# The first four stages on whole float32 operands, the RMS norm taken in at PSUM, and two transfers moved

### What is the reference?

```python
def rmsnorm(x, g):
    xf = x.astype(jnp.float32)
    y = xf * lax.rsqrt(jnp.mean(xf * xf, axis=-1, keepdims=True) + RMS_EPS)
    return (y * g.astype(jnp.float32)).astype(x.dtype)

def modulate(h, shift, scale):
    return h * (1 + scale[:, None, :]) + shift[:, None, :]

def rglru_mixer(h, w_in, conv_w, conv_b, w_gates, b_gates, lru_lambda, w_out):
    B, S, _ = h.shape
    u = h @ w_in
    y_br = jax.nn.gelu(u[..., :LRU_WIDTH])
    x_br = u[..., LRU_WIDTH:]
    xp = jnp.pad(x_br, ((0, 0), (CONV_WIDTH - 1, 0), (0, 0)))
    xc = sum(xp[:, k:k + S, :] * conv_w[k] for k in range(CONV_WIDTH)) + conv_b
    xb = xc.reshape(B, S, LRU_HEADS, LRU_BLOCK)
    g = jnp.einsum('bshi,hio->bsho', xb, w_gates)
    ...
    log_a = -LRU_C * r * jax.nn.softplus(-lru_lambda.astype(jnp.float32))
    a = jnp.exp(log_a)
    mult = jnp.sqrt(-jnp.expm1(2.0 * log_a))
    b = mult * (i * xc.astype(jnp.float32))
    _, hs = lax.associative_scan(_lru_combine, (a, b), axis=1)
    return (hs.astype(h.dtype) * y_br) @ w_out

def first_block(...):
    cs = jax.nn.silu(c)
    for l in range(DEPTH):
        ...
        mod = cs @ mod_w[l] + mod_b[l]
        ...
        h = modulate(rmsnorm(x, norm_mix[l]), sh_m, sc_m)
        mix = rglru_mixer(h, ...) if l < N_A_LAYERS else moba_mixer(h, ...)
        x = x + g_m[:, None, :] * mix
        h = modulate(rmsnorm(x, norm_ffn[l]), sh_f, sc_f)
        x = x + g_f[:, None, :] * swiglu(h, ffn_w_gate[l], ffn_w_up[l], ffn_w_down[l])
    return rmsnorm(x, final_norm)
```

### Which lines change?

The weights of lru_x, lru_gates, lru_y and lru_out are multiplied whole, one float32 matmul for three, and so are their activations; these chunks have no high and low part. The input of lru_x and lru_y is x times the modulation's scale (HX), with two leading columns that carry the shift; the norm's root is multiplied in when a result leaves PSUM, and the shift is added there. The 16 first modulation tiles come ahead of all weights, in six transfers and another order. The bias rows go out one by one in ffn_up0, at its tiles 12 to 26, and consts, meta and heads in ffn_down0. The modulation tiles of q (8) and attn_out (4) are worked off elsewhere: lru_x 10 (8), lru_gates 8 (6), lru_y 6 (0), ffn_down0 20 (18); ffn_up0 keeps its 34 but none in its first 8 chunks. The recurrence beside lru_y begins once all gates are done, its square is formed by a second exponential on ScalarE, and lru_y's results are kept in YB until gelu takes them after the last exponential.

```diff
+FIRST_MODS = ((8, 4), (12, 4), (0, 4), (4, 2), (6, 1), (7, 1))
...
-    ph = [Phase("lru_x", "conv_split", 10, lead=4, mods=8, **seq), Phase("lru_gates", "gates", 10, "XC", (4,), mods=6, **seq),
-          Phase("lru_y", "act", 10, **seq),
-          Phase("lru_out", "resid", 8, "XC", (5, 5), norm="ffn0", mods=10, **seq),
-          Phase("ffn_up0", "glu", 44, lead=4, mods=34, raw=4, raw_of="ffn0", raw_rhs="RA", **seq),
-          Phase("ffn_down0", "resid", 8, "F", (8, 8, 6), norm="kv", mods=18, **seq),
+    mix = dict(raw=10, raw_of="mix0", raw_rhs="HX", plain=True, **seq)
+    ph = [Phase("lru_x", "conv_split", 10, mods=10, **mix),
+          Phase("lru_gates", "gates", 10, "XC", (4,), mods=8, plain=True, **seq),
+          Phase("lru_y", "act", 10, mods=6, **mix),
+          Phase("lru_out", "resid", 8, "XC", (5, 5), norm="ffn0", mods=10, plain=True, **seq),
+          Phase("ffn_up0", "glu", 44, lead=4, mods=34, quiet=8, raw=4, raw_of="ffn0", raw_rhs="RA", **seq),
+          Phase("ffn_down0", "resid", 8, "F", (8, 8, 6), norm="kv", mods=20, **seq),
           Phase("kv_k", "act", 4, lead=4, raw=4, raw_of="kv", raw_rhs="H", **seq),
           Phase("kv_v", "vtok", 4, raw=4, raw_of="kv", raw_rhs="H", **seq),
-          Phase("q", "act", 8, "Y", mods=8, **seq),
-          Phase("attn_out", "resid", 8, norm="ffn1", lead=4, mods=4, **seq),
+          Phase("q", "act", 8, "Y", **seq),
+          Phase("attn_out", "resid", 8, norm="ffn1", lead=4, **seq),
...
-            p.seq.append(Chunk(g, t, q, sum(p.parts[:q]), p.parts[q], q == len(p.parts) - 1, g % NS, g // NS))
-            g += 1
-
-        m = len(p.seq)
+            p.seq.append(Chunk(g, t, q, sum(p.parts[:q]), p.parts[q], q == len(p.parts) - 1, g % NS, g // NS, None if p.plain else cut))
+            g, cut = g + 1, cut + (not p.plain)
+
+        m = len(p.seq) - p.quiet
         if p.kind == "resid":
             m = [x.g for x in p.seq if x.t == 4][-1] - p.seq[0].g
-        p.mods_at = [(i + 1) * p.mods // m - i * p.mods // m if i < m else 0 for i in range(len(p.seq))]
+        p.mods_at = [0] * p.quiet + [(i + 1) * p.mods // m - i * p.mods // m if i < m else 0 for i in range(len(p.seq) - p.quiet)]
...
+            if x.cut is None:
+                return
+            eng.wait_ge(hi_ready, x.cut + 1)
...
-                sp.dma_start(MW8[:, 4 * q:4 * q + 4, :], a["mod_w"][4 * q:4 * q + 4].rearrange("u p n -> p u n"))\
-                    .then_inc(mod_first[q], 16)
+                m, n = FIRST_MODS[q]
+                sp.dma_start(MW8[:, m:m + n, :], a["mod_w"][m:m + n].rearrange("u p n -> p u n")).then_inc(mod_first[q], 16)
...
-            load_first(1)
-            load_first(2)
-            for p, x in chunks_all[:4]:
-                load(p, x)
-            load_first(3)
+            for q in range(1, len(FIRST_MODS)):
+                load_first(q)
             mods_of = [m for p in ph for m in p.mod_tiles]
-            for p, x in chunks_all[4:]:
+            for p, x in chunks_all:
...
-                if p.name == "lru_x" and x is p.seq[-1]:
+                if p.name == "ffn_up0" and x.t in range(12, 28, 2):
+
+                    h = (x.t - 12) // 2
                     sp.wait_ge(side["bias_row"], 1)
-                    sp.dma_start(bias_rows, BR[:, :].unsqueeze(1).to_broadcast([8, P, BIASW])).then_inc(side["bias_out"], 16)
-                if p.name == "ffn_up0" and x is p.seq[12]:
+                    sp.dma_start(bias_rows[h:h + 1], BR[h:h + 1, :].unsqueeze(1).to_broadcast([1, P, BIASW]))\
+                        .then_inc(side["bias_out"], 16)
+                if p.name == "ffn_down0" and x is p.seq[0]:
+
+                    sp.wait_ge(side["bias_out"], 16 * 8)
                     sp.dma_start(CS[:, :], a["consts"]).then_inc(loaded["consts"], 16)
                     sp.dma_start(X[:, :, 0:META], a["meta"]).then_inc(loaded["meta"], 16)
                     sp.dma_start(SM[0:16, EAL:EAL + 4], a["heads"]).then_inc(loaded["heads"], 16)
-                    sp.wait_ge(side["bias_out"], 16)
-
-                    sp.wait_ge(side["lru_lo"], LT)
+                if p.name == "ffn_down0" and x is p.seq[8]:
+
+                    sp.wait_ge(side["lru_y32"], LT)
                     sp.dma_start(BT[:, :, :], bass.AP(tensor=bias_rows.tensor, offset=P - 1,
                                                       ap=[[BIASW - 1, P], [P * BIASW, 8], [1, SEQ]])).then_inc(loaded["bias"], 16)
...
+            def plain(ps, x, wcol, rhs, k, off, n, first, last):
+
+                return pe.matmul(ps, raw[:, x.slot, wcol * P:(wcol + 1) * P], rhs[0][:, k, off:off + n], start=first, stop=last)
+
+            def weights(x):
+
+                if x.cut is None:
+                    pe.wait_ge(raw_ready[x.slot], 16 * (x.gen + 1))
+                else:
+                    pe.wait_ge(lo_ready, x.cut + 1)
+
             def gates(p, x):
                 s, t = p.bank[x.t], x.t
-                pe.wait_ge(lo_ready, x.g + 1)
+                weights(x)
                 pe.wait_ge(bank_free[s], p.use[t])
                 if t % 2 == 0:
-                    pe.wait_ge(sig["low"], by["lru_x"].base["low"] + t + 2)
+                    pe.wait_ge(sig["mixed"], by["lru_x"].base["mixed"] + t + 2)
                 for g in range(2):
                     for k in range(2):
-                        last = three(bank[s][:, g * SEQ:(g + 1) * SEQ], x, 2 * g + k, rhs_of["XC"],
+                        last = plain(bank[s][:, g * SEQ:(g + 1) * SEQ], x, 2 * g + k, rhs_of["XC"],
                                      2 * (t // 2) + k, 0, SEQ, k == 0, k == 1)
                 last.then_inc(chunk_done, 1)
...
+                        product = plain if p.plain else three
+                        last = product(bank[p.bank[x.t]][:, 0:p.T + more], x, k, rhs, x.at + k, off - more, p.T + more,
+                                       x.part == 0 and k == 0, x.final and k == x.kb - 1)
...
-            run("lru_x", split("mix0"))
+            run("lru_x")
             run("lru_gates")
             run("lru_y")
-            run("lru_out", (side["lru_lo"], 0))
+            run("lru_out", (side["lru_y32"], 0))
...
+                if p.name == "lru_y":
+                    cut()
+                    return
...
+                if p.kind == "conv_split":
+
+                    act.wait_ge(bank_free[s], free)
+                    act.activation(CI[:, s, 3:3 + p.T], CO[:, s, 0:p.T], ACT.Identity, bias=col(SM, shift_col[p.name] + t))\
+                        .then_inc(sig["gated"], 1)
+                    act.wait_ge(sig["gated"], p.base["gated"] + t + 1)
+                    act.activation(CO[:, s, 0:p.T], CI[:, s, 0:p.T], ACT.Identity, bias=col(PV, PCOL["lru_conv_b"] + t),
+                                   scale=col(PV, PCOL["lru_conv_w"] + t)).then_inc(side["lru_tapped"], 1)
+                    return
+                if p.kind == "conv_silu":
...
             def recurrence_beside(name):
                 def decay(t):
+
+                    if t == 0:
+                        act.wait_ge(side["gate_in"], LT)
+                    if t >= 8:
+                        act.wait_ge(side["gate_m2"], t - 7)
                     act.wait_ge(side["gate_tanh"], t + 1)
+                    act.activation(S8[:, t % 8, 0:SEQ], LA[:, t, :], ACT.Exp, scale=SM[:, SPL2 + t:SPL2 + t + 1])
                     act.activation(LA[:, t, :], LA[:, t, :], ACT.Exp, scale=SM[:, SPL + t:SPL + t + 1])\
                         .then_inc(side["gate_a"], 1)
                     if t:
                         input_factor(t - 1)
-                run(name, beside=decay)
+                for t in range(LT):
+                    decay(t)
                 input_factor(LT - 1)
+                table("gelu_apprx_tanh_and_others")
+                p = by[name]
+                for t in range(LT):
+                    act.wait_ge(bank_free[p.bank[t]], p.use[t] + 1)
+                    act.activation(YB[:, t, :], YB[:, t, :], ACT.Gelu_apprx_tanh, bias=col(SM, shift_col[name] + t))\
+                        .then_inc(side["lru_gelu"], 1)
+                run(name)
...
+            act.wait_ge(const_ready, 2)
+            softplus(SM[:, SPT:SPT + LT], SM[:, SPW:SPW + 10], SM[:, SPW + 20:SPW + 30], SM[:, SPW + 10:SPW + 20], 1)
             root("mix0", SEQ)
-            for g in range(4):
-                make_high(g)
+            act.wait_ge(side["x_scale"], 1)
             for k in range(DT8):
-                high_h("mix0", k, META, SEQ, Hh)
-            for g in range(4, HI_AHEAD):
-                make_high(g)
-            softplus(SM[:, SPT:SPT + LT], SM[:, SPW:SPW + 10], SM[:, SPW + 20:SPW + 30], SM[:, SPW + 10:SPW + 20], 1)
+                act.activation(HX[:, k, META:], X[:, k, META:], ACT.Identity, scale=col(SM, GS + k)).then_inc(side["x_in"], 1)
             run("lru_x")
             run("lru_gates")
             log_exp()
             recurrence_beside("lru_y")
-            table("gelu_apprx_tanh_and_others")
```

(136 more changed lines are left out.)

46 lines of the change are left out of this document (20 added, 26 removed).

### What does the profiler show before the change?

How to read it: one execution, slowest core, us unless ns; L and a number is a source line. 1 busy time by engine, 2 the same in 40 slices (tenths; PEclk the granted TensorE clock), 3 DMA queues, 4 the chain that set the end, 5 groups by cost and what they waited for, 6 DMA issues and landing times.

```text
span 2393.5 us, 41628 instructions
## 1 busy us (share of the span) xinstructions
PE 2208.3 (92%) x17390; PEld 2176.7 (91%) x17390; DVE 1620.5 (68%) x2624; ACT 1203.7 (50%) x1986; POOL 25.2 (1%) x32
## 2 busy tenths in 40 slices
PE   4587999879999999899999899989998999998998
PEld 3577999879999999799999899989998999998998
DVE  6798887866657686765556576487767656566763
ACT  3374544545444475535355544454755444555543
POOL 0000000000010000000000100010000000001000
PEclk8788999999999999999999999999999999999999
DMA  7656996736655564353544455545643535444654
GB/s 297 189 193 244 378 338 234 240 129 221 206 174 168 177 194 144 106 164 119 168 124 135 142 174 175 170 152 181 196 159 106 166 119 174 124 141 151 186 179 120
DMA packets 122993, 428.24 MB, mean 179 GB/s; under 512 B 14328, under 2 KB 18616, under 8 KB 122168
## 3 DMA queue, kind: packets, MB, share of 16 engines
q1 hardware_dynamic: 122808, 425.58, 54.9%
HBM read 422.87 MB, written 2.66 MB: 178 GB/s over the span
## 4 chain that ended last, share of the span: by engine, by line
PE 79%; DVE 11%; ACT 5%; DMA 3%; issue 1%; SPq 1%; DVEq 0%; ACTq 0%
PE stream L477 25%; PE stream L479 24%; PE stream L478 24%; DVE w_lo L379 2%; PE side L599 2%; PE side L592 1%; DMA raw<-in_lru_gates 1%; ACT w_hi L829 1%; DVE mod_raw L1292 1%; DMA mod_raw_first<-in_mod_w 1%; ACT L998 1%; DMA raw<-in_ffn_up 1%; DVE scratch L1684 1%; PE side L533 0%; DVE x_res L1357 0%
## 5 line engine op out<-in xcount | busy, mean ns | idle before, releaser
L477 PE MATMUL stream<-h_hi,w_hi 128*128 128x272 f32 (+2 forms) x3568 | 1038.7, 291 | 61.5 <-DVE h_lo L1525 20.3
L479 PE MATMUL stream<-h_hi,w_lo 128*128 128x272 f32 (+2 forms) x3568 | 1026.5, 288 | 0.0
L478 PE MATMUL stream<-h_lo,w_hi 128*128 128x272 f32 (+2 forms) x3568 | 1024.4, 287 | 0.0
L379 DVE TENSOR_TENSOR w_lo<-raw,w_hi 128x1024 fp32r<-128x1024 f32 (+3 forms) x696 | 825.1, 1191 | 166.8 <-ACT w_hi L829 164.7
L829 ACT CAST w_hi<-raw 128x1024 fp32r<-128x1024 f32 (+3 forms) x696 | 700.6, 1023 | 283.3 <-DMA raw<-in_ffn_down 90.1
L477 PEld LDWEIGHTS stream<-h_hi,w_hi 128*128 128x128 f32 x3568 | 680.7, 191 | 68.1 <-issue 58.9
L479 PEld LDWEIGHTS stream<-h_hi,w_lo 128*128 128x128 f32 x3568 | 680.0, 191 | 0.0
L478 PEld LDWEIGHTS stream<-h_lo,w_hi 128*128 128x128 f32 x3568 | 679.4, 190 | 0.7
L477 PE MATMUL stream<-f_hi,w_hi 128*128 128x256 f32 (+1 forms) x704 | 198.9, 283 | 0.0
L479 PE MATMUL stream<-f_hi,w_lo 128*128 128x256 f32 (+1 forms) x704 | 198.6, 282 | 0.0
L478 PE MATMUL stream<-f_lo,w_hi 128*128 128x256 f32 (+1 forms) x704 | 198.1, 281 | 0.0
(11 more groups left out here) (322 smaller groups left out, 2879.6 us busy)
## 6 DMA issues: line engine op xcount, KB each, us to landing
raw<-in_ffn_up SPq DMA_DIRECT2D x176, 512.0 KB, 3.9
mod_raw<-in_mod_w SPq DMA_DIRECT2D x96, 512.0 KB, 5.2
raw<-in_ffn_down SPq DMA_DIRECT2D x64, 512.0 KB, 3.7
raw<-in_a_cx SPq DMA_DIRECT2D x32, 512.0 KB, 3.9
raw<-in_up_a SPq DMA_DIRECT2D x32, 512.0 KB, 3.6
raw<-in_up_b SPq DMA_DIRECT2D x32, 512.0 KB, 3.6
raw<-in_up_c SPq DMA_DIRECT2D x32, 512.0 KB, 3.6
raw<-in_b_kq SPq DMA_DIRECT2D x32, 512.0 KB, 3.6
```

The source lines that it names most:

```text
L379: eng.tensor_tensor(w_lo[:, x.slot, 0:x.kb * P], raw[:, x.slot, 0:x.kb * P], w_hi[:, x.slot, 0:x.kb * P].bitcast(F32), ALU.subtract).then_ ...
L477: pe.matmul(ps, w_hi[:, x.slot, W], rhs[0][:, k, off:off + n], start=first, stop=False)
L478: pe.matmul(ps, w_hi[:, x.slot, W], rhs[1][:, k, off:off + n], start=False, stop=False)
L479: return pe.matmul(ps, w_lo[:, x.slot, W], rhs[0][:, k, off:off + n], start=False, stop=last)
```

### How fast was the old version?

| quantity | value |
|---|---|
| median of three runs | 2396.18 us (2394.57 to 2396.47) |
| the profiled execution: time, span | 2395.47 us, 2393.5 us |
| busy: TensorE, its weight loads, VectorE, ScalarE | 92%, 91%, 68%, 50% |
| DMA over the span | 428.24 MB, mean 179 GB/s |
| low part of a weight chunk, VectorE L379 | x696, 825.1 us, mean 1191 ns |
| high part of a weight chunk, ScalarE L829 | x696, 700.6 us, mean 1023 ns |
| modulation tile, VectorE L1292 | x96 in the ring, 117.1 us, mean 1220 ns |
| lru_x to lru_out, first product to last | about 40.6 to 190.7 us |
| granted clock, mean of the span | 0.969 |

### What was predicted before the run?

Up to ffn_up0 it took VectorE and transfers, not TensorE, as the bound; from there TensorE is full. 43 us earlier at ffn_up0, less 6 us stall, plus 7 us in attention gave 44 us: 2352 us, range 2332 to 2376 us.

### What happened to the run time?

Faster: a run takes 1.4% less time than it did.

The changed kernel takes 2363.07 us (median of four runs, 2357.53 to 2365.18) against 2395.79 us for the kernel before (2394.57 to 2396.47, four runs): ratio 0.9859, 95% interval 0.9847 to 0.987.

A forecast was written before the change was run, and what follows sets the result against it.

The forecast's parts named there:

- The queue wait: Bias rows in SyncE's queue behind lru_x delay the gate weights by 33.0 us; removing this gains perhaps 20 us net.
- The price of a whole float32 product: On TensorE, 0.27 us for 256 columns against 0.35 us for three split ones; 280 products cost about 75 us, not 99.
- The start of ffn_up0: First product of ffn_up0 expected near 160 us instead of 203.5 us, 43 us earlier.
- 40 less 13 us for VectorE: Before ffn_up0, not splitting spares VectorE about 40 us of low parts; 10 more modulation tiles cost 13 us.
- the prelude: Loading 16 modulation tiles ahead of the weights should end the prelude some 5 us earlier.
- The price in ffn_up0: 6 us of stall in ffn_up0 from the eight bias rows (about 15 us of DMA time) and modulation-tile packing.
- The forecast stall by packing the modulation tiles: In ffn_up0, 34 modulation tiles packed into 36 chunks, counted with the bias rows in 6 us of stall.
- Attention: Attention loses 12 modulation tiles of 1.3 us from VectorE, on its chain there; 7 us of them saved.

### Why the kernel became 33 us faster, and what the prediction had right and wrong

**The main cause.** Before, the four stages up to ffn_up0 were bound by VectorE (busy for 135.4 us of 162.5) and by one wait in the transfer queue. Multiplying float32 operands whole takes the low parts of 46 weight chunks, 44 us of work, from VectorE. With as much VectorE work put back into the changed kernel (subtractions of the same sizes whose results nothing reads, 43.4 us in the trace), and nothing else, ffn_up0 began 16.6 us later and the kernel took 2381.56 us instead of 2363.07: 18.5 us of the 32.7 gained. The stretch from the first product of lru_x to that of ffn_up0 shows the same in steps: 162.9 us before; 148.2 us with the transfers alone moved (VectorE busy for 135.4); 146.8 us with the whole change and the subtractions put back (VectorE busy for 136.2); 130.2 us with the whole change (VectorE busy for 98.9). So the moved transfers brought 14.7 us of that stretch, the room on VectorE 16.6 us, and all else in it 1.4 us.

The rest is smaller. With the 12 modulation tiles put back beside attention and the others as before, the kernel took 2368.39 us, 5.3 us more. With the bias rows put back behind lru_x it took 2365.32 us, 2.3 us more, which the spread of the runs does not tell from nothing. The first product stands 4.8 us earlier in the trace. Taken one by one the four make 30.9 us; that they may be added was not tested.

**The queue wait, predicted as 20 us net.** The prediction said that the late gate weights cost 33 us of which 20 would be gained. With the transfers alone moved in the kernel before, ffn_up0 began 14.6 us earlier, but 10.2 us of it went back inside ffn_up0, and the kernel took 2390.97 us, 5 us less. The wait was real and on the chain, but its removal is nearly a trade: in the changed kernel sending the rows early costs 14.9 us ahead of ffn_up0 and saves 14.5 us behind.

**The price of a whole float32 product: the step that failed.** The prediction read 24 records of float32 matmuls in 3.5 us as 24 products, 0.27 us for 256 columns, and said that 280 of them would take 75 us and set no limit. The program makes 12 products there, four groups in three parts each. The trace after has 560 records for 280 products: two instructions each, 0.217 us apart, 0.433 us a product, more than the 0.35 us of the three split ones. TensorE went from 110.7 us busy in 162.5 to 124.3 us in 130.0, and 113.7 us of it stand as one piece in the chain. The Trainium skill, "FP8 and Floating Point Precision", section TensorE Precision Notes, has true float32 as four passes through the array; an estimate by it, at one column a cycle of 2.4 GHz, is 4 x 258 columns = 0.43 us, and the trace agrees with its 0.433 us. What the higher price cost here is smaller than the work: with 92 of the 280 products left out the last product of the four stages started 19.4 us earlier and ffn_up0 only 9.2 us earlier, since its first weights then took 9.66 us to land instead of 4.19.

**The start of ffn_up0, predicted near 160 us,** was 166.0: 37.5 us earlier instead of 43. The prediction named 20 us for the queue wait, 40 less 13 us for VectorE, and 5 us for the prelude (the first 16 modulation tiles, ahead of lru_x). These make 52 us; it took 43 and did not say what the other 9 would be lost to. The runs show 14.6, 16.6 and 4.8 us, together 36.0. So the near hit was in part luck: two terms too large, and a discount without a reason. That the missing limit of TensorE is what kept VectorE's room at 16.6 us instead of 27 fits the 9.2 us that fewer products gave, but no run tested the two together.

**The price in ffn_up0, predicted as 6 us,** was 6.5 us, in part by accident. With seven of the eight bias rows left out ffn_up0 took 129.7 us instead of 141.2 and the kernel 2351.22 us, 11.9 us less. The 11.5 us are of one execution each; over the changed kernel and its five variants ffn_up0 took 136.6 to 141.2 us with all rows in it and 129.7 or 130.3 us with one or none, so that the rows cost 6 to 12 us there. consts and the bias table, 1.7 and 1.0 MB, moved behind its last load. The forecast stall by packing the modulation tiles did not come.

**The stretch from ffn_down0 to q was not in the sum.** It grew by 7.8 us, from 101.8 to 109.6. Most of it shows as TensorE's wait for the residual ahead of kv_k, 11.6 us instead of 4.6; in the chain the kv_k weights ahead of it take 7.08 us to land instead of 3.58. consts and the bias table now stand among the loads of ffn_down0, where the waits for weights are 35.0 us instead of 29.3, and two more modulation tiles are worked off. Moving the transfers is not enough for it: in the kernel before with the transfers alone moved the stretch took 102.3 us. With the modulation as before it was 104.0 us, with one bias row 105.3, with the rows behind lru_x 106.0. How the 7.8 us divide was not isolated, as each reading is of one execution.

**Attention, predicted as 7 us,** gave 8.0: from the first product of q to that of ffn_up1 took 68.6 us instead of 76.6, and with the 12 tiles put back 76.6 again. The sum is then 37.5 - 6.5 - 7.8 + 8.0 = 31.2 us, the 31.1 by which the span fell; the prediction had 43 - 6 + 7 = 44. The time lay within the range because the two misses, 5.5 us at the start of ffn_up0 and 7.8 us from ffn_down0 to q, were of a size that the range allowed, and not because the limit was seen.

### What carries over to other kernels?

Splitting float32 into high and low parts saves little on TensorE against the whole product (0.35 us for 0.433 here) and costs a cast and a subtraction for each weight block. Where VectorE is the limit, as in these stages with a recurrence and a convolution, the whole product was the faster one. Where TensorE is full, as in the feed-forward stages, whole products would lengthen it by 0.08 us each; that is an estimate from the two prices, and no run tried it. Count instructions per product before a price is read from records: one matmul in the program can be two in the trace. A slow transfer that was moved from a stage with less busy DMA engines into one where they are 98% busy was nearly a trade here (14.9 us for 14.5), although it had stood on the chain before.

### What did the runs show of the hardware?

- A whole float32 matmul of 128 x 128 weights by 256 or 258 columns is two TensorE instructions with a weight load each, 0.217 us apart at a granted clock of 0.99 to 1.00; a split one of 256 columns is one instruction, 0.118 us apart.
- The first products after an idle stretch ran at a lower clock: 0.50 granted from 26 to 36 us, when TensorE was idle, 0.72 in the 10 us after, 1.00 then on. With 92 products left out TensorE idled more, and from the first product of lru_gates to ffn_up0 the granted clock was 0.88 instead of 0.99.
- Seven of the eight bias rows, 1.4 MB in 896 rows of 1.5 KB from one partition at a time, cost 6 to 12 us where the DMA engines were busy already. Their bytes alone, at the 364 GB/s of that stage in the kernel before, would be 3.8 us. While all eight went out as one transfer in the kernel before, from 60 to 85 us, the DMA engines were 45 to 64% busy and moved 54 to 105 GB/s, the loads behind it included.
